# Norm gains applied in PSUM on both sides of a stage boundary, and an earlier split of a stage's first weight unit

## What was changed

The pre gain is no longer a broadcast row ahead of the transposes. All pre gains are loaded once, as columns (gT), and h itself is transposed; VectorE then multiplies the transposed values in PSUM by the column, broadcast along the tokens, ahead of XH and XL. The post gain is multiplied in place in the PSUM bank of the stage's output, and the PLE product too is left in PSUM. The PLE stage's projection of the second token half moves behind the first gate product of the first half. Behind an FFN, the subtraction of the next stage's first weight unit stands ahead of the boundary's work on VectorE.

```diff
-        QG = place("QG", [P, D])
+        gT = place("gT", [P, NS, KT])
...
             if stages[s][0] == "ple":
-                return gsb[:, t, half(b)], sem("ple_done"), 4 * sum(k == "ple" for k, _ in stages[:s]) + n + 1
+                return PS[:, 4 + n, :], sem("ple_done"), 4 * sum(k == "ple" for k, _ in stages[:s]) + n + 1
...
-            dve.tensor_tensor(hn[:, t, half(b)], src, PG[:, half(b)], ALU.mult).then_inc(sem("post_y"), 1)
+            dve.tensor_tensor(src, src, PG[:, half(b)], ALU.mult).then_inc(sem("post_y"), 1)
...
-            dve.scalar_tensor_tensor(h[:, t, half(b)], hn[:, t, half(b)], col(s, t, POST_RS), h[:, t, half(b)],
+            dve.scalar_tensor_tensor(h[:, t, half(b)], PS[:, 4 + 2 * t + b, :], col(s, t, POST_RS), h[:, t, half(b)],
...
-        def normed(dve, s, t, b):
-            h_ready(dve, s, t, b)
-            if (t, b) == (0, 0):
-                dve.wait_ge(sem("qg"), 16 * (s + 1))
-            dve.tensor_tensor(hn[:, t, half(b)], h[:, t, half(b)], QG[:, half(b)], ALU.mult)\
-               .then_inc(sem("hn_done"), 1)
...
-                pe.wait_ge(sem("hn_done"), 4 * s + 2 * t + a_ + 1)
+                h_ready(pe, s, t, a_)
                 for q in range(4):
                     kt = 4 * a_ + q
-                    ins = pe.transpose(PS[:, x_bank(s, t, a_), q * P:(q + 1) * P], hn[:, t, kt * P:(kt + 1) * P],
+                    ins = pe.transpose(PS[:, x_bank(s, t, a_), q * P:(q + 1) * P], h[:, t, kt * P:(kt + 1) * P],
...
         def x_high(act, s, t, halves=(0, 1)):
             for a_ in halves:
-                act.wait_ge(sem("x_tr"), 4 * s + 2 * t + a_ + 1)
+                act.wait_ge(sem("x_gain"), 4 * s + 2 * t + a_ + 1)
...
+        def x_gained(dve, s, t):
+            for a_ in range(2):
+                dve.wait_ge(sem("x_tr"), 4 * s + 2 * t + a_ + 1)
+                dve.tensor_tensor(x_psum(s, t, a_), x_psum(s, t, a_),
+                                  gT[:, s, 4 * a_:4 * a_ + 4].unsqueeze(2).broadcast_to([P, 4, P]), ALU.mult)\
+                   .then_inc(sem("x_gain"), 1)
+
         def x_low(dve, s, t):
+            x_gained(dve, s, t)
             for a_ in range(2):
...
         def boundary_dve(dve, s, done, split_to):
             m = first[s] if s < NS else n_units
-            behind(dve, s - 1, 0)
+            if s and s < NS and stages[s - 1][0] == "ffn":
+                split_to(m)
+            if s:
+                behind(dve, s - 1, 0)
...
-            for t in range(2):
-                pe.wait_ge(sem("post_sq"), 4 * (s - 1) + 2 * t + 2)
-                pe.wait_ge(sem("post_y"), 4 * (s - 1) + 2 * t + 2)
-                wide(pe, u, t, 4 + 2 * t, p_hi, p_lo, 0, True, True)
-
-            for j, t in [(0, 0), (0, 1), (1, 0), (2, 0), (3, 0), (1, 1), (2, 1), (3, 1)]:
+            for j, t in [(-1, 0), (0, 0), (-1, 1), (0, 1), (1, 0), (2, 0), (3, 0), (1, 1), (2, 1), (3, 1)]:
+                if j < 0:
+                    h_ready(pe, s, t)
+                    wide(pe, u, t, 4 + 2 * t, p_hi, p_lo, 0, True, True)
+                    continue
...
-            pool.dma_start(QG[:, :], a["pre_g"][0, :].partition_broadcast(P)).then_inc(sem("qg"), 16)
+            pool.dma_start(gT[:, :, :], a["pre_gt"]).then_inc(sem("gt"), 16)
```

More of the change, by code:

```diff
@@ L129, in sem @@
             return sems[name]
-        for name in ("raw0", "raw1", "raw2", "w_hi", "w_lo", "w_used", "x_loaded0", "x_loaded1", "consts", "pg", "qg",
-                     "out_done", "ple_done", "post_sq", "post_y", "post_rs", "h_new", "pre_sq", "pre_rs", "hn_done",
-                     "x_tr", "x_hi", "x_lo", "gate", "silu", "up", "acted", "h_tr", "h_hi", "h_lo",
+        for name in ("raw0", "raw1", "raw2", "w_hi", "w_lo", "w_used", "x_loaded0", "x_loaded1", "consts", "pg", "gt",
+                     "out_done", "ple_done", "post_sq", "post_y", "post_rs", "h_new", "pre_sq", "pre_rs",
+                     "x_tr", "x_gain", "x_hi", "x_lo", "gate", "silu", "up", "acted", "h_tr", "h_hi", "h_lo",
                      "act_chain", "dve_chain", "pool_chain", "stored"):
@@ L306, in update_h @@
             dve.wait_ge(sem("post_y"), 4 * s + 2 * t + b + 1)
-            dve.scalar_tensor_tensor(h[:, t, half(b)], hn[:, t, half(b)], col(s, t, POST_RS), h[:, t, half(b)],
+            dve.scalar_tensor_tensor(h[:, t, half(b)], PS[:, 4 + 2 * t + b, :], col(s, t, POST_RS), h[:, t, half(b)],
                                      ALU.mult, ALU.add).then_inc(sem("h_new"), 1)
         def behind(dve, s, t):
[L312 to L318, removed]
-            for b in range(2):
[L320 to L323, removed]
-        def normed(dve, s, t, b):
-            h_ready(dve, s, t, b)
-            if (t, b) == (0, 0):
-                dve.wait_ge(sem("qg"), 16 * (s + 1))
-            dve.tensor_tensor(hn[:, t, half(b)], h[:, t, half(b)], QG[:, half(b)], ALU.mult)\
-               .then_inc(sem("hn_done"), 1)
+            if stages[s][0] == "ple":
+                ple_product(dve, s, t, 0)
+                ple_product(dve, s, t, 1)
+            for b in range(2):
+                gained(dve, s, t, b)
+            dve.wait_ge(sem("post_rs"), 2 * s + t + 1)
+            for b in range(2):
+                update_h(dve, s, t, b)
         def x_bank(s, t, a_):
@@ L408, in boundary_dve @@
                 return
+            if s == 0:
+                dve.wait_ge(sem("gt"), 16)
             split_to(m)
@@ L411, in boundary_dve @@
             split_to(m + 1)
-            behind(dve, s - 1, 1)
+            if s:
+                behind(dve, s - 1, 1)
             x_low(dve, s, 1)
@@ L429, in load_gains @@
             pool.dma_start(PG[:, :], a["post_g"][s, :].partition_broadcast(P)).then_inc(sem("pg"), 16)
-            if s + 1 < NS:
-                pool.wait_ge(sem("hn_done"), 4 * s + 4)
-                pool.dma_start(QG[:, :], a["pre_g"][s + 1, :].partition_broadcast(P)).then_inc(sem("qg"), 16)
         def ffn_chunk_pe(pe, f, s, g, c, k=None, half=False):
@@ L661, in ple_product @@
             dve.wait_ge(sem("ple_sig"), 4 * stages[s][1] + n + 1)
-            dve.tensor_tensor(gsb[:, t, half(b)], PS[:, 4 + n, :], gsb[:, t, half(b)], ALU.mult)\
+            dve.tensor_tensor(PS[:, 4 + n, :], PS[:, 4 + n, :], gsb[:, t, half(b)], ALU.mult)\
                .then_inc(sem("ple_done"), 1)
@@ L2032 @@
         "stream": stream_of(STAGES, w),
-        "pre_g": gains_of(STAGES, w, "pre"),
+        "pre_gt": gains_of(STAGES, w, "pre").reshape(len(STAGES), KT, P).transpose(2, 0, 1),
         "post_g": gains_of(STAGES, w, "post"),
```

## The program it belongs to

```python
def rmsnorm(x, g):
    y = x * lax.rsqrt(jnp.mean(x * x, axis=-1, keepdims=True) + NORM_EPS)
    return y * g

for i in range(DEPTH):                                   # DEPTH = 2
    f = swiglu(rmsnorm(h, ffn1_pre_g[i]), ffn1_w_in[i], ffn1_w_down[i])
    h = h + 0.5 * rmsnorm(f, ffn1_post_g[i])
    hn = rmsnorm(h, mix_pre_g[i])
    mixed = ...                                          # gMLP + SSD (i = 0), latent attention (i = 1)
    h = h + rmsnorm(mixed, mix_post_g[i])
    f = swiglu(rmsnorm(h, ffn2_pre_g[i]), ffn2_w_in[i], ffn2_w_down[i])
    h = h + 0.5 * rmsnorm(f, ffn2_post_g[i])
    gate = sigmoid(rmsnorm(h, ple_pre_g[i]) @ ple_w_gate[i])
    h = h + rmsnorm(gate * (p[i] @ ple_w_proj[i]), ple_post_g[i])
```

## Baseline

| What | Before |
|---|---|
| median of three runs | 1189.14 us |
| the profiled execution's own time | 1189.17 us |
| its span in the profile | 1187.3 us |
| TensorE (PE) busy | 1146.4 us, 97% of the span |
| VectorE (DVE) busy | 685.1 us, 58% |
| ScalarE (ACT) busy | 553.2 us, 47% |
| GpSimd (POOL) busy | 110.7 us, 9% |
| subtraction of one weight unit, WL, on VectorE | 182 times, 2300 ns on average |
| rounding of one weight unit, WH, on ScalarE | 183 times, 1912 ns on average |
| chain that ended last | PE 85%, DVE 9%, ACT 2%, POOL 2% |

### Its profile

The page is one execution under the profiler, slowest core; times in us unless marked ns, Lnnn a source line. Parts: engine busy times, 40 slices in busy tenths (PEclk is TensorE's granted clock), DMA queues, the critical chain, the costliest instruction groups (busy, mean ns, idle before and its releaser), DMA issues.

```text
span 1187.3 us, 14463 instructions
## 1 busy us (share of the span) xinstructions
PE 1146.4 (97%) x5536; PEld 939.8 (79%) x5540; DVE 685.1 (58%) x725; ACT 553.2 (47%) x583; POOL 110.7 (9%) x130
## 2 busy tenths in 40 slices
PE   7999999999899999999989999998999999999997
PEld 4888888788788788888777888886867778888875
DVE  5555445677886754455675454448754474544565
ACT  5433444467434544433554434436644454344443
POOL 3000001201600200000131000004000020000012
PEclk9999999999999999999999999999999999999999
DMA  7754553744344555554455555553521255545541
GB/s 272 241 199 177 181 208 124 270 174 144 120 146 142 187 212 181 182 203 177 142 213 185 211 177 185 199 182 129 191 72 71 107 185 208 183 177 196 188 147 53
DMA packets 30537, 205.92 MB, mean 173 GB/s; under 512 B 3504, under 2 KB 3536, under 8 KB 7072
## 3 DMA queue, kind: packets, MB, share of 16 engines
q1 hardware_dynamic: 27216, 194.00, 45.7%
q0 software_dynamic: 3280, 11.35, 3.0%
HBM read 204.29 MB, written 1.05 MB: 173 GB/s over the span
## 4 chain that ended last, share of the span: by engine, by line
PE 85%; DVE 9%; POOL 2%; ACT 2%; issue 1%; DMA 1%; DVEq 0%; POOLq 0%; ACTq 0%
PE PS L197 26%; PE PS L199 25%; PE PS L198 25%; DVE WL L173 3%; PE PS L490 2%; PE PS L1503 1%; DVE h L307 1%; DVE hn L331 1%; PE PS L1502 1%; DVE XL L371 1%; DMA QG<-pre_g 1%; PE PS L344 1%; PE PS L1521 1%; ACT junk L266 1%; POOL hn L1323 0%
## 5 line engine op out<-in xcount | busy, mean ns | idle before, releaser
L173 DVE TENSOR_TENSOR WL<-raw,WH 128x2048 fp32r<-128x2048 f32 x182 | 418.3, 2300 | 303.6 <-ACT WH L167 303.6
L167 ACT ACTIVATE WH<-raw 128x2048 fp32r<-128x2048 f32 x183 | 349.8, 1912 | 293.4 <-PE PS L199 287.9
L197 PE MATMUL PS<-WH,XH 128*128 128x512 f32 (+2 forms) x992 | 377.9, 381 | 8.8 <-DVE XL L371 6.6
L199 PE MATMUL PS<-WL,XH 128*128 128x512 f32 (+2 forms) x992 | 372.7, 376 | 0.0
L198 PE MATMUL PS<-WH,XL 128*128 128x512 f32 (+2 forms) x992 | 372.7, 376 | 0.0
L197 PEld LDWEIGHTS PS<-WH,XH 128*128 128x128 f32 x992 | 187.1, 189 | 47.6 <-DVE WL L173 9.9
L199 PEld LDWEIGHTS PS<-WL,XH 128*128 128x128 f32 x992 | 187.0, 189 | 33.8
L198 PEld LDWEIGHTS PS<-WH,XL 128*128 128x128 f32 x992 | 187.2, 189 | 31.7
L197 PE MATMUL PS<-WH,HH 128*128 128x512 f32 x320 | 124.9, 390 | 0.0
L199 PE MATMUL PS<-WL,HH 128*128 128x512 f32 x320 | 124.6, 389 | 0.0
L198 PE MATMUL PS<-WH,HL 128*128 128x512 f32 x320 | 124.6, 389 | 0.0
(11 more groups left out here) (252 smaller groups left out, 1036.5 us busy)
## 6 DMA issues: line engine op xcount, KB each, us to landing
raw<-stream SPq DMA_DIRECT2D x183, 1024.0 KB, 4.8
QG<-pre_g POOLq DMA_DIRECT2D x8, 512.0 KB, 7.5
PG<-post_g POOLq DMA_DIRECT2D x8, 512.0 KB, 6.6
h<-x SPq DMA_DIRECT2D x2, 512.0 KB, 7.4
out<-h SPq DMA_DIRECT2D x4, 256.0 KB, 2.0
wsT<-gm_w POOLq DMA_DIRECT2D x1, 512.0 KB, 10.8
gm_g<-gm_g POOLq DMA_DIRECT2D x1, 512.0 KB, 9.3
gm_b<-gm_b POOLq DMA_DIRECT2D x1, 512.0 KB, 13.8
```

Of the source, the lines that this page charges most:

```text
L167: act.activation(WH[:, n % RING, :], raw[:, n % RING, :], ACT.Copy).then_inc(sem("w_hi"), 1)
L173: dve.tensor_tensor(WL[:, n % RING, :], raw[:, n % RING, :], WH[:, n % RING, :], ALU.subtract).then_inc(sem("w_lo"), 1)
L197: pe.matmul(out_ap, xh, wh, start=start, stop=False)
L199: return pe.matmul(out_ap, xh, wl, start=False, stop=stop)
```

## Expected

TensorE, busy for 97% of the span, was taken to bound the kernel; 1189.1 + 2.5 (boundaries) + 7.2 (two PLE stages) gave about 1198.8 us. Forecast 1198.5 us, 8 chances in 10 for 1193 to 1203 us.

## Timing with the edit

The edit cost 0.61% of the run time.

| | Before | After |
|---|---|---|
| median | 1189.06 us (4 runs, 1188.89 to 1189.94) | 1196.36 us (4 runs, 1195.28 to 1197.80) |
| after over before | | 1.0061, 95% interval 1.0043 to 1.0078 |
| the profiled execution's own time, its span | 1189.17 us, 1187.3 us | 1195.28 us, 1193.6 us |

The kernel became slower by 7.3 us at the median. The profiled execution of after is the fastest of its four runs, so the traces show 6.3 us of it (1193.6 - 1187.3).

What follows compares the result with a forecast made beforehand.

Steps and rivals of the forecast that it cites:

- The standstill: Each PLE stage, before the second half's gate product: TensorE idle 3.8 us, for 1.57 + 0.26 us before; net +2.6 us.
- a wait of 0.6 us for h: Each PLE stage: a new wait for h of about 0.6 us, counted within the +2.6 us a stage.
- The slow restart: Each PLE stage, after TensorE's idleness: about 1 us added for slow running, giving +3.6 us twice, 7.2 us.
- The step that failed: Five stage boundaries, second token half: both gain products stand ahead of the first XL on VectorE; +2.5 us in all.
- The start: Kernel start: the broadcast row's load, ending last, might shrink by a microsecond; part of the opposite case, about 1184 us.
- The gain product in PSUM: Stage boundaries: each gain product that leaves comes back behind the transposes as a PSUM product, at about 0.69 us.

## Afterwards

### Why the prediction was right in direction and size, and where a step was wrong

The main cause of the slowdown is ScalarE's place in the queue in the two PLE stages, together with TensorE's new order there. The second projection now comes behind the first gate product, but ScalarE still splits weight unit m+3 ahead of XH of the second half, and that split waits until the second projection has used unit m. XH and XL then come wholly behind the projection, TensorE stands still for 3.87 us in each stage, and at or soon after the restart its clock falls. Letting ScalarE make XH first, with nothing else altered, took the changed kernel from 1196.36 to 1184.76 us, which is 0.9960 of the kernel before (0.9946 to 0.9974). TensorE's new order alone, put into the kernel before, brought the same 3.87 us and 1201.36 us. The old order, put back into the changed kernel, gave 1193.72 us, since the projection then waits 2.87 us for h: the harm lies in the two lists together, and ScalarE's is the one whose change removes it.

- **The standstill.** The prediction put it at 3.8 us, and its cost at 2.6 us a stage, net of the waits that go. The trace has 3.87 us, and 2.22 and 2.24 us net. The difference is a term that was too large: a wait of 0.6 us for h ahead of the transposes, which measured 0.16 us.
- **The slow restart.** The prediction added about 1 us a stage. The traces have 1.60 and 1.59 us, with matmuls at 0.63 us instead of 0.39 us. With the standstill filled by products of zeros the granted clock stayed at 1.00 and the time fell from 1196.36 to 1192.61 us, by 3.75 us over the two stages, so the term was real and undersized. The Trainium skill, in "TensorE: Matmul & The Clock Gate", section "HAM oscillation — how this bites in real kernels", describes a kernel in which a wait between two groups of matmuls lets the engine fall back to half clock, so that the next group starts slow. The trace agrees in the main, with a granted clock of 0.60 behind the wait and 1.00 where it was filled, though in the first PLE stage three products still ran at full speed behind the wait. Too large a standstill and too small a restart nearly cancel: 3.6 us a stage forecast, 3.83 us in the traces.
- **The step that failed: "0.7 us more at each of the three boundaries into an FFN behind another stage, and at about 0.2 us net at the two from FFN to a mixer: +2.5 us".** As a sum of waits it was near: in the stretches with these five boundaries TensorE stands still 1.93 us longer. The second half waits 1.47 us for XL at each of the three boundaries into an FFN, and 1.38 and 1.47 us at the two into a mixer, since both gain products stand ahead of the first XL. The first half's wait for XL grew as well at the three (0.84 to 1.22, 1.07 to 1.80 and 0.85 to 1.22 us) and fell at the two (0.74 to 0.31 and 0.83 to 0.40 us). But the step put at nothing what the same move takes away. The transposes need only h, not h times the gain row, and several short stops merge into a few long ones; in the same stretches TensorE is busy 4.21 us less. About 0.24 us a stop, worked out from the starts of its products, is an estimate of what a stop costs beyond its wait. From PLE to FFN, where the wait ahead of the transposes fell from 2.68 to 1.41 us and TensorE kept its clock (1.00 behind the wait, 0.52 before), the clock is part of it. The steps in the traces are -0.12 and -0.84 us into the mixers and -0.07, -1.15 and -0.10 us into the FFNs: -2.3 us in place of +2.5 us. This was read from the traces; no run changed the number of stops alone.
- **The start.** The prediction named the load of the broadcast row as what ends last at the start, as a possible gain. It did leave the chain, and the first matmul with weights starts at 13.54 us for 14.68 us before. But ScalarE's split of the second unit stands behind XH, the next unit's first product waits 0.91 us for its low half, and the second half then waits 1.47 us for XL; the first FFN is 0.82 us later than before. This was read from the traces alone.
- **The gain product in PSUM.** The prediction charged it at the 0.69 us of the old product in SBUF, and it took 0.70 us. The Trainium skill, in "VectorE: DVE Perf Modes", section "The perf-mode tier table (the rule you actually need)", gives a float32 tensor_tensor the same tier from SBUF and from PSUM. The trace agrees: medians of 692 ns from SBUF and 700 ns with source and destination in PSUM.

That the forecast of 1198.5 us lies only 2.1 us above the measured 1196.36 us is in part luck: the boundaries were put 4.8 us too high, while the PLE stages and the start came out 1.3 us higher than forecast. Of 0.57 us more inside the hybrid stage, 0.37 us is a longer wait for GpSimd (3.88 us for 3.51 us); why GpSimd is later there, and the -0.53 us at the end of the kernel, are not explained here.

### What to carry to other kernels

When one engine's order is changed, read the lists of the engines that feed it and look for an entry that waits for what was moved back; in a strict list it holds all that stands behind it, though that be ready. Moving an operation to the other side of a step should be booked with both signs: what now waits longer, and what starts earlier because it needs less. A standstill on TensorE should be charged with its length and with the slow stretch behind it, and the number of stops should be counted beside their length.

### What was not expected of the hardware

The four runs of the changed kernel spread over 2.5 us, with mean granted clocks of 0.994 (1195.28 us), 0.993 (1196.24 us), 0.991 (1196.48 us) and 0.990 (1197.80 us), the slower the lower. With XH made first on ScalarE, and the standstill gone, five runs lay within 0.8 us at 0.995 to 0.996. That the standstill makes the times less steady is not shown, though: 15 runs of the kernel before, which has no such standstill, spread over 2.5 us as well, at 0.993 to 0.997.

The same length of standstill did not bring the same fall of the clock. The 3.87 us stood in both PLE stages and in the kernel before with TensorE's new order alone, yet the clock behind them in the first PLE stage was 0.60 and 0.50 on average in these two traces. In the changed kernel it fell with the fourth product behind the wait in the first PLE stage (0.58 us, then 0.63 us), and by the first product in the second (0.66 us). A wait of 1.41 us left the clock at 1.00.
